# Streaming-encoder block: the embedding norm's two rows fetched once and spread by TensorE, q's projection one unit later, another order of the first transfers

## The edit

- The two rows of the embedding norm, `ln_emb_g` and `ln_emb_b`, are no longer fetched as 128 copies each (two transfers of 512 KB). Each is fetched once, 4 KB into one partition, by ScalarE's queue. TensorE spreads them over the partitions with four matmuls of one row of ones by 512 columns into PSUM banks 4 to 7. VectorE norms tile 0 from PSUM; ScalarE copies the banks to SBUF (`lng`, `lnb`) for the later tiles.
- TensorE's warm-up no longer waits for the identity: it multiplies zeros that GpSimd has set, six times ahead of the spreading and twice after it, in place of ten times.
- q's product moves behind ext_f. Tile 1 is transposed straight after own_i, tile 2 within q, and the transposes of own_f's and q's results sit within ext_f and ext_i.
- The queue loads tile 1 after granule 3 and tile 2 after granule 7; the small tables follow granule 11. The bounds (`lbl`) are laid out on the host as they stand in SBUF.
- ScalarE and VectorE take tiles, granules and evacuations in an order to match; the difference of the bounds' rows is kept in `fl` and no longer in `sg`, since `forget(0)` now comes earlier and writes `sg`.

The diff without the declarations (`norm_rows`, a [1, 2, 1024] tile in the space of `X`; the semaphores; the argument `t_bounds`):

```diff
--- before.py
+++ after.py
@@ -38,7 +38,7 @@
 LEVELS = [32, 16, 8, 4, 2, 1]
 NL = len(LEVELS)
 
-WARM_UP, KEEP_WARM = 10, 12
+WARM_UP, KEEP_WARM = 6, 12
 LVW = NL * CHUNK // 2
 KD = NL
 C_Q, C_F, C_I, C_G, C_BQ, C_BK, C_GATE = 0, 512, 1024, 1536, 2048, 2560, 2816
@@ -68,7 +68,7 @@
         return ids
 
     shared["f"], shared["i"] = block("w_in", C_F), block("w_in", C_I)
-    UNITS.extend([("own_f", shared["f"]), ("own_i", shared["i"]), ("q", block("w_in", C_Q)), ("ext_f", shared["f"]),
+    UNITS.extend([("own_f", shared["f"]), ("own_i", shared["i"]), ("ext_f", shared["f"]), ("q", block("w_in", C_Q)),
                   ("ext_i", shared["i"]), ("f0", shared["f"])])
     kv = block("w_in", C_BK, n=256)
     UNITS.extend([("own_kv", kv), ("ext_kv", kv), ("i0", shared["i"]), ("bq", block("w_in", C_BQ)),
@@ -246,6 +247,7 @@
     scanmask = sb("scanmask", [P, HALF], at=at_prod)
     valid = sb("valid", [P, 32])
     lbl = sb("lbl", [P, 2, HEADS])
+    ones = sb("ones", [1, P])
     lbd = sb("lbd", [P, HEADS])
     lb = sb("lb", [P, HEADS])
     oml = sb("oml", [P, HEADS])
@@ -379,16 +382,15 @@
 
         x_tile(0)
         sp.dma_start(ident[:, :], c_ident).then_inc(ident_in, 16)
-        sp.dma_start(lng[:, :], ln_emb_g.partition_broadcast(P)).then_inc(lng_in, 16)
-        sp.dma_start(lnb[:, :], ln_emb_b.partition_broadcast(P)).then_inc(lnb_in, 16)
-        for g in range(6):
+        for g in range(4):
             granule(g)
         x_tile(1)
-        for g in range(6, 12):
+        for g in range(4, 8):
             granule(g)
         x_tile(2)
-        with nc.allow_non_contiguous_dma(reason="small per-channel tables"):
-            sp.dma_start(lbl[:, :, :], lb_logits.rearrange("a (h p) -> p a h", p=P)).then_inc(small_in, 16)
+        for g in range(8, 12):
+            granule(g)
+        sp.dma_start(lbl[:, :, :], t_bounds).then_inc(small_in, 16)
         sp.dma_start(sinks[:, :], sink.partition_broadcast(P)).then_inc(small_in, 16)
         sp.dma_start(lbrow[:, :], lb_logits[0].partition_broadcast(P)).then_inc(lbrow_in, 16)
         sp.dma_start(omlrow[:, :], lb_logits[1].partition_broadcast(P)).then_inc(lbrow_in, 16)
@@ -576,19 +578,33 @@
         last_banks = [ps[:, 0, 0:HALF // 2], ps[:, 1, 0:HALF // 2]]
 
 
+        def transpose_own_f():
+            act_took(pe, "own_f")
+            transpose4(6, lambda h: fpre[:, P * h:P * (h + 1)], pe_fT)
+
+        def transpose_q():
+            act_took(pe, "q")
+            transpose4(7, lambda h: qpre[:, P * h:P * (h + 1)], pe_qT)
+
+        pe.wait_ge(pool_ones, 2)
+        for _ in range(WARM_UP):
+            mm(ps[:, 0, 0:P], S0[:, 0, :], S0[:, 0, :], True, True)
+        pe.wait_ge(rows_in, 32)
+        for half in range(2):
+            for row in range(2):
+                mm(ps[:, 4 + 2 * half + row, :], ones[0:1, :], norm_rows[0:1, row, HALF * half:HALF * (half + 1)], True, True
+                   ).then_inc(pe_rows, 1)
+        for _ in range(2):
+            mm(ps[:, 0, 0:P], S0[:, 0, :], S0[:, 0, :], True, True)
         pe.wait_ge(ident_in, 16)
-        warm(WARM_UP)
         transpose_tokens(0)
         tokens("own_f", 0)
         tokens("own_i", 0)
-        act_took(pe, "own_f")
-        transpose4(6, lambda h: fpre[:, P * h:P * (h + 1)], pe_fT)
-        tokens("q", 0, after={1: lambda: transpose_tokens(1)})
-        tokens("ext_f", 1, META)
-        transpose_tokens(2)
-        act_took(pe, "q")
-        transpose4(7, lambda h: qpre[:, P * h:P * (h + 1)], pe_qT)
-        tokens("ext_i", 1, META)
+        transpose_tokens(1)
+        pe.wait_ge(act_rows, 4)
+        tokens("ext_f", 1, META, after={0: transpose_own_f})
+        tokens("q", 0, after={1: lambda: transpose_tokens(2)})
+        tokens("ext_i", 1, META, after={0: transpose_q})
         tokens("f0", 2)
         decay_sums(0)
         tokens("own_kv", 0, n=256)
@@ -877,31 +893,39 @@
                 act.wait_ge(pe_KV, c)
             fn(eD[0:rows, :], ps[0:rows, 4, :], ACT.Exp).then_inc(act_eD, 1)
 
+        act.dma_start(norm_rows[0:1, 0, :], ln_emb_g.rearrange("(o n) -> o n", o=1)).then_inc(rows_in, 16)
+        act.dma_start(norm_rows[0:1, 1, :], ln_emb_b.rearrange("(o n) -> o n", o=1)).then_inc(rows_in, 16)
         w_high(1)
         hT_high(0)
+        w_high(3)
+        for half in range(2):
+            act.wait_ge(pe_rows, 2 * half + 2)
+            for row, to in enumerate((lng, lnb)):
+                copy(to[:, HALF * half:HALF * (half + 1)], ps[:, 4 + 2 * half + row, :]).then_inc(act_rows, 1)
+            w_high(4 + half)
+        taken("own_f", fpre[:, :])
         w_high(8)
-        taken("own_f", fpre[:, :])
+        taken("own_i", pv[:, :])
+        hT_high(1)
         w_high(10)
-        taken("own_i", pv[:, :])
+        forget(0)
         w_high(12)
-        hT_high(1)
-        taken("q", qpre[:, :])
-        w_high(14)
 
         act.wait_ge(dve_lbd, 1)
         fn(lb[:, :], lbd[:, :], ACT.Sigmoid)
         fn(oml[:, :], lbd[:, :], ACT.Sigmoid, scale=-1.0)
-        fn(lbrow[:, :], sg[:, :], ACT.Sigmoid)
-        fn(omlrow[:, :], sg[:, :], ACT.Sigmoid, scale=-1.0).then_inc(act_lb, 1)
+        fn(lbrow[:, :], fl[:, :], ACT.Sigmoid)
+        fn(omlrow[:, :], fl[:, :], ACT.Sigmoid, scale=-1.0).then_inc(act_lb, 1)
         act.wait_ge(pe_fT, 1)
         fn(fst[:, :, :].rearrange("p h n -> p (h n)"), ps[:, 6, :], ACT.Sigmoid).then_inc(act_fs, 1)
 
-        act.wait_ge(act_lb, 1)
-        forget(0)
         hT_high(2)
+        taken("q", qpre[:, :])
         act.wait_ge(pe_qT, 1)
         fn(qsig[:, :], ps[:, 7, :], ACT.Sigmoid).then_inc(act_qs, 1)
         log_tables()
+        w_high(14)
+        values(0)
         w_high(16)
         act.wait_ge(dve_of, 1)
         fn(fst[:, :, :], fst[:, :, :], ACT.Ln).then_inc(act_oln, 1)
@@ -910,7 +934,6 @@
         act.wait_ge(dve_scan, 1)
         fn(QE[:, :], pin[:, 2, :], ACT.Exp)
         fn(decay[:, :], heads4(pin[:, 2, :])[:, :, CHUNK - 1], ACT.Exp).then_inc(act_Eq, 1)
-        values(0)
         decays(0)
         forget(1)
 
@@ -1182,34 +1205,36 @@
             link(V.bn_stats(stats[:, 0, half, :], xb[:, 0, HALF * half:HALF * (half + 1)]))
         V.bn_aggr(mv[:, 0, :], stats[:, 0, 0:2, :].rearrange("p a b -> p (a b)")).then_inc(dve_stats, 1)
         dve.wait_ge(dve_stats, 1)
-        dve.wait_ge(lng_in, 16)
         for half in range(2):
             hs = slice(HALF * half, HALF * (half + 1))
-            link(V.scalar_tensor_tensor(xb[:, 0, hs], xb[:, 0, hs], mv[:, 0, 0:1], lng[:, hs], ALU.subtract, ALU.mult))
+            dve.wait_ge(pe_rows, 2 * half + 2)
+            link(V.scalar_tensor_tensor(xb[:, 0, hs], xb[:, 0, hs], mv[:, 0, 0:1], ps[:, 4 + 2 * half, :], ALU.subtract,
+                                        ALU.mult))
             if half == 0:
                 dve.wait_ge(pool_rstd, 1)
-                dve.wait_ge(lnb_in, 16)
-            V.scalar_tensor_tensor(xb[:, 0, hs], xb[:, 0, hs], rstd[:, 0:1], lnb[:, hs], ALU.mult, ALU.add
+            V.scalar_tensor_tensor(xb[:, 0, hs], xb[:, 0, hs], rstd[:, 0:1], ps[:, 5 + 2 * half, :], ALU.mult, ALU.add
                                    ).then_inc((dve_h0, dve_h)[half], 1)
         w_low(1)
         hT_low(0)
-        w_low(6)
+        w_low(4)
         stats_x(1)
+        w_low(5)
+        dve.wait_ge(act_rows, 4)
+        norm_x(1)
+        w_low(8)
+        hT_low(1)
         w_low(9)
-        norm_x(1)
+        stats_x(2)
+        w_low(10)
+        norm_x(2)
         w_low(12)
-        stats_x(2)
-        hT_low(1)
-        norm_x(2)
 
         dve.wait_ge(small_in, 32)
         dve.wait_ge(lbrow_in, 32)
         V.tensor_tensor(lbd[:, :], lbl[:, 0, :], lbl[:, 1, :], ALU.subtract)
         mark(V.tensor_scalar(negsink[:, :], sinks[:, :], -1.0, None, ALU.mult))
-        V.tensor_tensor(sg[:, :], lbrow[:, :], omlrow[:, :], ALU.subtract).then_inc(dve_lbd, 1)
-        w_low(13)
+        V.tensor_tensor(fl[:, :], lbrow[:, :], omlrow[:, :], ALU.subtract).then_inc(dve_lbd, 1)
         hT_low(2)
-        w_low(14)
         dve.wait_ge(act_lb, 1)
         link(V.tensor_scalar(noml[:, :], oml[:, :], -1.0, None, ALU.mult))
         mark(V.memset(scanmask[:, :], 1.0))
@@ -1234,10 +1259,11 @@
                              ALU.add).then_inc(dve_scan, 1)
         dve.wait_ge(act_qs, 1)
         V.tensor_tensor(pin[:, 0, :], ps[:, 7, :], qsig[:, :], ALU.mult).then_inc(dve_q, 1)
+        w_low(14)
         stats_x(3)
-        w_low(16)
         decayed_keys(0)
         forget(1)
+        w_low(16)
         norm_x(3)
         log_low(1)
         w_low(17)
@@ -1544,6 +1570,8 @@
                 pool.wait_ge(dve_h, i - 1)
             inv_sqrt(rstd[:, i % 2:i % 2 + 1], mv[:, i % 2, 1:2], LN_EPS).then_inc(pool_rstd, 1)
 
+        G.memset(S0[:, 0, :], 0.0).then_inc(pool_ones, 1)
+        G.memset(ones[:, :], 1.0).then_inc(pool_ones, 1)
         G.memset(neghalf[:, :], -0.5).then_inc(pool_const, 1)
         pool.wait_ge(pool_const, 1)
         inv_std(0)
@@ -1630,6 +1658,7 @@
```

(9 more changed lines are left out.)

## The program it belongs to

```python
h = layer_norm(concat([meta, x], 1), ln_emb_g, ln_emb_b)      # 16 + 1024 tokens, D = 1024
lower_bounds = cumsum(softmax(lb_logits, axis=0), axis=0)     # (2, 512)
proj = h @ w_in[0]       # a_q, a_f, a_i, a_g: 512 columns each; b_q 512; b_k, b_v 128 each; gates 2 x 1024
f = lb + (1 - lb) * sigmoid(a_f);  k = 1 - f;  q = silu(a_q);  v = a_i
out_a = gated_linear_recurrence(q, k, v, log(f))              # over all earlier tokens, chunks of 64
out_b = sliding_window_attention(rope(b_q), rope(b_k), b_v, sink)
merged = sigmoid(g_a + b) * (out_a @ w_proj_a) + sigmoid(g_b + b) * (out_b @ w_proj_b)
h = layer_norm(ALPHA * h + merged @ w_o, ln1_g, ln1_b)
h = layer_norm(ALPHA * h + square(relu(h @ w_up)) @ w_down, ln2_g, ln2_b)
return h[:, 16:]
```

## Where the time went without the edit

| | before |
|---|---|
| median of 3 runs | 360.66 us |
| the profiled execution's own time | 360.52 us |
| its span, slowest core (core 0) | 358.5 us |
| spans of the eight cores | 353.1 to 358.5 us |
| busy: TensorE, VectorE, ScalarE, GpSimd | 91%, 76%, 58%, 9% |
| chain that ended last | TensorE 59%, VectorE 24%, DMA 5%, ScalarE 4% |
| moved by DMA | 73.75 MB, mean 206 GB/s |

### One profiled run, no edit

How to read it: one execution, slowest core, us unless ns; L and a number is a source line. 1 busy time by engine, 2 the same in 40 slices (tenths; PEclk the granted TensorE clock), 3 DMA queues, 4 the chain that set the end, 5 groups by cost and what they waited for, 6 DMA issues and landing times.

```text
span 358.5 us, 4384 instructions; the slowest of 8 cores (353.1 to 358.5 us)
## 1 busy us (share of the span) xinstructions
PE 327.7 (91%) x1649; PEld 265.5 (74%) x1649; DVE 273.1 (76%) x366; ACT 209.6 (58%) x279; POOL 31.5 (9%) x44
## 2 busy tenths in 40 slices
PE   2698999989979999999999979798999999999991
PEld 2486558768868787878788867586788888888881
DVE  1789679998981858885617897786897778769675
ACT  1465766646740567546517978270869659757730
POOL 1010007900010001000000050001000000000001
PEclk9788999989998999999999987897988889889897
DMA  7998640735326100044999996786699999999901
GB/s 164 357 341 245 209 125 3 205 117 177 87 94 177 59 0 2 0 118 102 316 297 321 316 303 204 202 265 198 191 299 325 324 338 319 324 346 340 346 14 59
DMA packets 22628, 73.75 MB, mean 206 GB/s; under 512 B 4048, under 2 KB 4432, under 8 KB 22480
## 3 DMA queue, kind: packets, MB, share of 16 engines
q1 hardware_dynamic: 22608, 73.48, 65.7%
HBM read 72.39 MB, written 1.05 MB: 205 GB/s over the span
## 4 chain that ended last, share of the span: by engine, by line
PE 59%; DVE 24%; DMA 5%; ACT 4%; issue 3%; SPq 2%; POOL 1%; POOLq 0%; DVEq 0%; ACTq 0%
PE ps L454 55%; DVE w_lo L1083 8%; DMA w_raw<-in_weights 5%; PE ps L540 2%; ACT w_hi L819 2%; DVE xb L1096 1%; SPq L378 1%; DVE hT_lo L1120 1%; DVE stats L1089 1%; PE ps L534 1%; DVE log_lo L1150 1%; DVE X L1252 1%; DVE X L1251 1%; POOL rstd L1539 1%; DVE eD L1158 1%
## 5 line engine op out<-in xcount | busy, mean ns | idle before, releaser
L1083 DVE TENSOR_TENSOR w_lo<-w_raw,w_hi 128x1024 fp32r<-128x1024 f32 x118 | 137.9, 1224 | 6.0 <-ACT w_hi L819 5.9
L819 ACT ACTIVATE w_hi<-w_raw 128x1024 fp32r<-128x1024 f32 x118 | 116.5, 1051 | 25.1 <-DMA w_raw<-in_weights 24.9
L454 PE MATMUL ps<-w_hi,hT_hi 128*128 128x512 f32 (+2 forms) x280 | 114.8, 410 | 5.8 <-DVE w_lo L1083 2.3
L454 PE MATMUL ps<-w_lo,hT_hi 128*128 128x512 f32 (+2 forms) x280 | 112.3, 401 | 0.0
L454 PE MATMUL ps<-w_hi,hT_lo 128*128 128x512 f32 (+2 forms) x280 | 112.0, 400 | 0.0
L454 PEld LDWEIGHTS ps<-w_hi,hT_hi 128*128 128x128 f32 (+1 forms) x280 | 54.2, 194 | 21.9 <-issue 7.1
L454 PEld LDWEIGHTS ps<-w_hi,hT_lo 128*128 128x128 f32 (+1 forms) x280 | 54.2, 194 | 13.0 <-issue 0.3
L454 PEld LDWEIGHTS ps<-w_lo,hT_hi 128*128 128x128 f32 (+1 forms) x280 | 53.9, 193 | 11.5 <-issue 0.3
L454 PE MATMUL ps<-w_hi,uT_hi 128*128 128x512 f32 (+1 forms) x68 | 28.1, 413 | 0.0
L454 PE MATMUL ps<-w_lo,uT_hi 128*128 128x512 f32 (+1 forms) x68 | 27.3, 402 | 0.0
L454 PE MATMUL ps<-w_hi,uT_lo 128*128 128x512 f32 (+1 forms) x68 | 27.3, 402 | 0.0
(11 more groups left out here) (215 smaller groups left out, 404.5 us busy)
## 6 DMA issues: line engine op xcount, KB each, us to landing
w_raw<-in_weights SPq DMA_DIRECT2D x118, 512.0 KB, 6.8
xb<-in_x_prior SPq DMA_DIRECT2D x7, 512.0 KB, 7.5
gates<-in_b_gate SPq DMA_DIRECT2D x1, 1024.0 KB, 6.3
lng<-in_ln_g SPq DMA_DIRECT2D x2, 512.0 KB, 8.7
lnb<-in_ln_b SPq DMA_DIRECT2D x2, 512.0 KB, 9.8
xb<-in_x_own SPq DMA_DIRECT2D x2, 256.0 KB, 3.7
lng<-in_ln_emb_g SPq DMA_DIRECT2D x1, 512.0 KB, 8.1
lnb<-in_ln_emb_b SPq DMA_DIRECT2D x1, 512.0 KB, 8.9
```

Of the source, the lines that this page charges most:

```text
L454: return nc.tensor.matmul(o, lhsT, rhs, start=start, stop=stop, skip_group_check=True)
L819: return fn(dst, src, ACT.Copy)
L1083: V.tensor_tensor(w_lo[:, s, :], w_raw[:, s, :], w_hi[:, s, :].bitcast(F32), ALU.subtract).then_inc(dve_wlo, 1)
```

## Expected

The start was taken as bound by what TensorE's first product needs: own tile normed, transposed, split, and first weight tile split. Terms -3.4 - 1.2 + 2.3 = -2.3 us gave 358.4 us, range 355.9 to 360.6.

## Timing with the edit

Run time went up by 2.7%.

The changed kernel takes 370.98 us (median of 4 runs, 370.51 to 371.64) where the kernel before takes 361.1 us (median of 4): ratio 1.027, 95% interval 1.023 to 1.031. It is 2.7% slower, where 0.6% faster was forecast. Its profiled execution took 371.64 us, with a span of 369.4 us on core 3, the slowest (358.6 to 369.4 us over the cores).

What follows compares the result with a forecast made beforehand.

Steps and rivals of the forecast that it cites:

- the gain was taken to be carried to the end: Behind the opening: VectorE, then TensorE lead the chain, VectorE's weight work also starts earlier, so the 2.3 us gain lasts.
- an earlier first product: Opening: without the megabyte of broadcast copies, TensorE's first product starts at about 12.3 us, 3.4 us earlier than 15.70.
- a wait that goes: Inside q: the wait for its second weight tile, 1.16 us, disappears because q runs later.
- the new stop ahead of ext_f: TensorE ahead of ext_f: waits for the second tile's high part, 1.03 us, and low part, 1.22; some 2.3 us.
- The spreading: Opening on TensorE: a 512-column broadcast costs near 0.8 us, four some 3.2 us, overlapping the row statistics.
- The strongest rival: VectorE full from 13 us, q's chain ends later, stop before ext_f 4 to 5 us, clock drops: 362.0 us; no separate chance.
- The bounds' layout: Small tables: the plain layout unblocks them, counted as nothing since their readers are not last.

## Afterwards

### Why the prediction was wrong

**The main cause: q's product was what TensorE did while the second tile was normed, transposed and split, and q's early end was what let the next weights in.** With the order of before put back on every engine, and all the rest of the change kept, the kernel takes 0.991 of the time before; with q behind ext_f it takes 1.027, and the same 1.027 when the norm's rows are fetched in the old way. So q's move, with the orders of ScalarE and VectorE that go with it, costs about 3.6% (1.027 / 0.991 = 1.036), some 13 us. The rest of the change together (the rows' path, the warm-up, the first transfers, the bounds' layout) brings 0.9% in the old order.

**Where the 13 us lie.** Edits to the changed kernel divide them.
- About 1% is the own forget gate's logarithm. Granules 12 to 15 reuse q's four buffers, so their transfers wait for q's products (issued at 45.4 us on the slowest core, 32.9 before), with the save of the normed tile and the fourth tile between them in the one queue. ScalarE rounds granules 14 and 15 ahead of the logarithm, whose input is ready at 56.58 us on the slowest core and which starts at 62.91. With only the rounding moved behind the logarithm, the ratio is 1.016; with only the save and the fourth tile issued first, 1.018. The Trainium skill, "Perfetto Trace Analysis", section "Tensor Engine Instruction (MATMUL, LD_WEIGHTS)", has ScalarE as a strict FIFO, in which nothing overtakes; the trace agrees, with 6.3 us on the slowest core in which a ready logarithm stood behind two copies whose data landed only at 60.7 and 61.9 us.
- About 0.6% may be where the own gate's tables stand, behind ext_f's result: with them moved ahead of it and the logarithm ahead of the roundings of granules 12 and 13, on top of the other edits (the save first, the rounding behind the logarithm, the second tile's norm behind the low parts of granules 5 to 7), the ratio goes from 1.016 to 1.009. The intervals (1.009 to 1.022, and 1.005 to 1.013) overlap, so this part is less sure than the first.
- The other 1.8% (1.009 / 0.991 = 1.018, 6.5 us) goes, as far as the runs show, with TensorE's lost time. With all these edits the results of q and ext_f are both taken at 49.6 us, with q ahead of ext_f at 43.0, 6.6 us apart, from a first product at 13.7 us in both. In this stretch TensorE's stops (of 0.2 us or more) come to 6.0 us on the average of the eight cores, and to 2.8 with q ahead. Behind long stops the clock is lower too: some 19 products start at the 0.43 us spacing in place of 0.23, and some 8 with q ahead, which is about 2.2 us more by an estimate (11 times 0.20). That makes 5.4 of the 6.6 us. That the 1.8% are TensorE's time is inferred from this match; no run took the stops away and left q behind. On the slowest core of the edited kernel the chain of waits is TensorE's products from 46 to 61 us, but ahead of that VectorE's norms and ScalarE's tables.

**The step that failed: the gain was taken to be carried to the end.** The forecast was -3.4 us for an earlier first product, -1.2 for a wait that goes and +2.3 for the new stop ahead of ext_f. The new stop was right: 2.53 us. The wait that goes, of q's second weight tile, did go: no core of the changed kernel stops inside q. But the sum ended there. It priced the stop by its length alone, where the granted clock fell to about half behind it (0.53 from 37 to 40 us on the slowest core). It did not ask when q's buffers come free, what is behind them in the queue, and what stands behind those granules on ScalarE; and it did not follow VectorE's new order, in which the second tile's norm (2.6 us, and the wait for its scale) goes ahead of own_i's next low part. TensorE stops 2.68 us there, and own_i's result comes at 32.5 us on average where it came at 30.0, although own_f's came 4.3 us earlier. Putting the norm behind the low parts brought own_i 4.5 us forward and the time nowhere: TensorE then waited 2.2 us for the norm itself (on the slowest core), since VectorE came to its end only after own_i was done.

**The mis-sized term: the first product.** It was forecast 3.4 us earlier and came 1.5 us earlier on average (14.1 for 15.6 us). The spreading was put at 0.8 us for a 512-column product, from 0.19 us for a warm-up instruction of 128 columns. A product has two instructions, so four times 0.19 is the time of one of them: the same rows give 1.55 us a product. Measured were 7.19 us for the four on six cores, 1.80 each, and 3.8 to 3.9 us on two. On these two cores the first product started at 12.25 and 12.03 us, as forecast (12.3); on the other six at 14.6 to 14.9. The Trainium skill, "FP8 and Floating Point Precision", section "TensorE Precision Notes", gives true FP32 four passes through the array; the trace agrees, with 1.80 us for such a product where a one-pass product of the same width is started every 0.43 us at the same clock level. This term was small beside the order: with the spreading as slow on the core compared (first product at 14.63 us) and q ahead again, the kernel was 0.9% faster than before.

**What was named as the other side, and what came.** The strongest rival gave 362 us: VectorE full, q's end later, a stop ahead of ext_f of 4 to 5 us, and TensorE's clock dropping there. q's end did come later (q and ext_f were both out at 50.4 us for 45.1) and the clock did drop, but the stop stayed at 2.5 us. A second stop inside own_i and the late granules made the loss, which was 10 us and not 1.

**The bounds' layout** was counted as nothing. The small tables' issues do move up (the last bound row is issued at 18.2 us in place of 30.2), and the changed kernel has no use of it, as its next granules wait for q. With q ahead again granule 12 is issued 3 us earlier than before, at 30.2 us on average for 33.2, so part of the 0.9% may be the layout's; no run separates it.

### What to carry to other kernels

When a product is moved in an order of work, write down what it covers and what its end sets free: the engine it kept busy while another tile was prepared, the buffers it gives back, every transfer that stands behind those buffers in the same queue, and every instruction that stands behind those transfers on the other engines. An instruction that waits for a transfer belongs behind any short one whose input is already there and whose result is on the chain: moving two roundings behind one logarithm was worth 1%. A stop of TensorE is to be priced with the clock behind it: here the granted clock read 0.50 in the 3 us behind a stop of 2.68 us. And a saving ahead of the first product is only worth what is still there one or two products later, which a mark per product, averaged over the cores, shows at once.

### What the runs showed of the hardware

The same spreading matmuls took 3.89 us on core 0 and 7.19 us on core 3 of the same execution, 0.49 and 0.90 us an instruction: TensorE's upper and lower level (2.4 and 1.2 GHz) by their length, at 4 us into the kernel and with the same twelve warm-up instructions of 2.93 us ahead. The two on their timelines, core 0 and core 3:

```profile
3.97 3.89 PE L456 MATMUL ps<-norm_rows,ones 1*128 1x512 f32 x8
4.01 7.19 PE L456 MATMUL ps<-norm_rows,ones 1*128 1x512 f32 x8
```

Six of the eight cores took 7.19 us for the spreading, two 3.8 to 3.9. The windows view of core 3 does not show the lower level here (us from start to end, length, busy times of PE, PEld, DVE, ACT and POOL, granted clock, DMA share, GB/s):

```profile
5.00:10.00 5.00, 5.00 (x7) 1.99 (x6) 2.14 (x4) 1.06 (x1) 0.76 (x2) 1.00 0.90 262
15.00:20.00 5.00, 5.00 (x13) 3.83 (x13) 4.24 (x5) 5.00 (x8) 0.00 (x0) 1.00 0.97 327
```

It says 1.00 for both stretches, while the products start every 0.43 us up to 19.9 us and every 0.23 us from 20.3 to 23.9. In the stretch from 27 to 30 us, where the products again start every 0.43 us, the same view says 0.50, so the spacing of 0.43 us is that of the lower level. The Trainium skill, "TensorE: Matmul & The Clock Gate", section "Seeing it yourself", warns that the recorded clock events have been seen to be unreliable; this case is one, and the spacing of equal products is the surer reading.
